# Conditioning weights tiled by rows instead of by columns

## What was changed

A group's four tiles hold 256 rows each, over all 1024 columns of the piece, instead of 256 columns over all rows. The products of a tile no longer wait for the other tiles, and TensorE itself counts each of a group's first three tiles as used when its products are done; ScalarE counts only the fourth. The order of the products (row chunk k, then quarter) is the same as before. On the host the weights are laid out to match.

```
         def ada_pe_products(pe, q, b, banks=2):
             if q >= banks:
                 pe.wait_ge(s_mod, q - banks + 1)
             for j in range(QUAD):
                 tile_in(pe, ada_tile(q, j))
-            ws = [tile(ada_tile(q, j), k=KC, c=256) for j in range(QUAD)]
-            for k in range(KC):
-                for j in range(QUAD):
-                    mm = pe.matmul(bank(b, 256)[32 * j:32 * j + 32], SC[:, k, :], ws[j][:, k, :],
-                                   start=k == 0, stop=k == KC - 1)
+                w = tile(ada_tile(q, j), a=2, g=QUAD, c=256)
+                for a in range(2):
+                    k = 2 * j + a
+                    for g in range(QUAD):
+                        mm = pe.matmul(bank(b, 256)[32 * g:32 * g + 32], SC[:, k, :], w[:, a, g, :],
+                                       start=k == 0, stop=k == KC - 1)
+                if j < QUAD - 1:
+                    mm.then_inc(w_used, 1)
             mm.then_inc(s_ada, 1)

         def ada_act(act, q, b):
             act.wait_ge(s_ada, q + 1)
-            act.sem_inc(w_used, QUAD)
+            act.sem_inc(w_used, 1)
...
     for l in range(2):
-        for n, t in enumerate(tiles_of(f["ada_w"][l])):
+        for n, t in enumerate(f["ada_w"][l].reshape(QUAD, 2, P, 6, QUAD * 256).transpose(3, 0, 2, 1, 4).reshape(-1, P, TILE)):
             w[ada_tile(6 * l + n // QUAD, n % QUAD)] = t
```

## What the kernel has to compute

```
def ada_mod(cond, w, b):
    mod = jax.nn.silu(cond) @ w + b
    return [m[:, None, :] for m in jnp.split(mod, 6, axis=-1)]
...
        sc1, scl1, gc1, sc2, scl2, gc2 = ada_mod(cond_ctx, ada_w[l], ada_b[l])
        sl1, sll1, gl1, sl2, sll2, gl2 = ada_mod(c, ada_w[l], ada_b[l])
        hc = modulate(rmsnorm(xc, norm_mix[l]), sc1, scl1)
        hl = modulate(rmsnorm(xl, norm_mix[l]), sl1, sll1)
        ... mixer (gated linear attention and windowed attention, or RWKV-7) ...
        xc = xc + gc1 * oc
        xl = xl + gl1 * ol
        ... mixture of experts, modulated and gated by the other three pieces ...
```

## Baseline

| | before |
|---|---|
| median of three runs | 1774.97 us (1774.42 to 1775.5) |
| the profiled execution: span | 1774.6 us |
| PE (matmul) busy | 1595.2 us, 90% |
| PEld (weight load) busy | 1175.2 us, 66% |
| DVE busy | 581.8 us, 33% |
| ACT busy | 450.8 us, 25% |
| weight stream | 272 loads of 1024 KB, median 6.7 us from issue to landing |
| HBM read | 304.35 MB |

### Profiler output for the unedited kernel

The page is one execution under the profiler, slowest core; times in us unless marked ns, Lnnn a source line. Parts: engine busy times, 40 slices in busy tenths (PEclk is TensorE's granted clock), DMA queues, the critical chain, the costliest instruction groups (busy, mean ns, idle before and its releaser), DMA issues. The chain is left out here.

```text
span 1774.6 us, 34902 instructions
## 1 busy us (share of the span) xinstructions
PE 1595.2 (90%) x14350; PEld 1175.2 (66%) x14351; DVE 581.8 (33%) x1456; ACT 450.8 (25%) x1044; POOL 265.4 (15%) x260
## 2 busy tenths in 40 slices
PE   2899877879999999959998898988879899999997
PEld 1454555448887777735557777777755687778885
DVE  2003572242111111350215667666542411111115
ACT  1213552221000000030126656566331210000001
POOL 0000040001000000110045445455410200000010
PEclk9898888899999999979999989899889999999999
DMA  7432646627887888912210000000004578888882
GB/s 316 153 110 79 281 196 255 252 108 300 323 321 303 317 321 323 377 49 95 99 44 4 6 5 6 6 5 6 6 18 176 226 304 306 322 322 322 311 345 84
DMA packets 54037, 328.33 MB, mean 185 GB/s; under 512 B 6646, under 2 KB 10038, under 8 KB 18712
## 3 DMA queue, kind: packets, MB, share of 16 engines
q1 hardware_dynamic: 43632, 290.07, 42.9%
q0 software_dynamic: 5184, 18.88, 2.7%
q10 hardware_dynamic: 5096, 17.58, 2.5%
HBM read 304.35 MB, written 22.16 MB: 184 GB/s over the span
## 5 line engine op out<-in xcount | busy, mean ns | idle before, releaser
L1403 PEld LDWEIGHTS ps<-arena,ring 128*128 128x128 f32 x4096 | 462.1, 192 | 18.0 <-issue 16.5
L1403 PE MATMUL ps<-arena,ring 128*128 (+1 forms) x4096 | 462.1, 275 | 3.0 <-DVE arena L1514 1.9
L1418 PE MATMUL ps<-ring,arena 128*96 128x512 f32 x512 | 225.3, 592 | 0.0
L296 PE MATMUL ps<-HT,ring 128*128 128x384 f32 x544 | 182.5, 499 | 15.2 <-PEq L362 8.2
L1463 ACT ACTIVATE arena<-ps 128x96 f32<-128x96 f32 x128 | 32.2, 251 | 613.2 <-PE ps L1403 613.0
L296 PEld LDWEIGHTS ps<-HT,ring 128*128 128x128 f32 x544 | 106.2, 196 | 91.2 <-issue 22.5
L1539 DVE TENSOR_TENSOR arena<-arena,ps 128x96 f32<-128x96 f32 x128 | 32.5, 254 | 407.5 <-ACT arena L1463 407.5
L1418 PEld LDWEIGHTS ps<-ring,arena 128*96 128x96 f32 x512 | 81.0, 163 | 118.2 <-issue 118.2
L1584 POOL DMA_INDIRECT arena<-moe_rows,arena x12 | 11.5, 956 | 611.5 <-DMA moe_rows<-arena 608.4
L296 PE MATMUL ps<-arena,ring 128*128 128x384 f32 x256 | 85.8, 499 | 18.9 <-DVEq L1985 18.9
L1551 DVE COPY arena<-ps 96x512 f32<-96x512 f32 x64 | 44.0, 687 | 172.1 <-PE ps L1418 171.6
(11 more groups left out here) (346 smaller groups left out, 2046.5 us busy)
## 6 DMA issues: line engine op xcount, KB each, us to landing
ring<-wstream SPq DMA_DIRECT2D x272, 1024.0 KB, 6.7
moe_rows<-arena ACTq DMA_DIRECT2D x28, 384.0 KB, 6.4
arena<-moe_tokens POOLq DMA_DIRECT2D x12, 512.0 KB, 8.7
moe_rows<-arena ACTq DMA_DIRECT2D x4, 512.0 KB
consts<-cst ACTq DMA_DIRECT2D x1, 1655.0 KB, 17.2
XT<-xT ACTq DMA_DIRECT2D x1, 1536.0 KB, 11.2
yT<-HT SPq DMA_DIRECT2D x3, 384.0 KB, 3.2
arena<-wa SPq DMA_DIRECT2D x1, 1024.0 KB, 5.1
```

The costliest lines, as they stand in the source:

```text
L296: mm = pe.matmul(bank(m % 8), w[:, k, m % 2 * P:m % 2 * P + P], rhs[:, k, :], start=k == 0, stop=k == KC - 1)
L1403: mm = pe.matmul(bank(f % 2, CAP, CAP * w), wt[:, k, f % 2 * P:f % 2 * P + P], tokens_of[u](k), start=k == 0, stop=k == KC - 1)
L1418: mm = pe.matmul(bank(4 + j, 512)[0:CAP], HIDG[:, f, :], wt[:, f, :], start=f == 0, stop=f == 3)
```

## Measured

Faster: a run takes 1.3% less time than it did.

| | before | after |
|---|---|---|
| median, us (runs beside each other) | 1774.7 (1773.91 to 1775.5) | 1753.9 (1752.56 to 1754.85) |
| the profiled execution: span, us | 1774.6 | 1750.8 |
| PE busy, us | 1595.2 | 1587.1 |
| DVE busy, us | 581.8 | 582.4 |
| ACT busy, us | 450.8 | 450.7 |

The ratio is 0.9874, with a 95% interval from 0.9862 to 0.9886: 20.8 us faster, against 15.5 forecast and a range whose lower end was 1755.5.

What follows compares the result with a forecast made beforehand. The prediction took the weight stream to bound the kernel in two places and the matmul engine elsewhere. It summed 1774.97 - 7 (start) - 8 (gated-linear-attention stage) to about 1759.5 us, range 1755.5 to 1764.

Steps and rivals of the forecast that it cites:

- the mechanism: Conditioning groups: slots come free one by one, the queue stays full, and only the last tile's quarter of products follows its landing.
- the two stages: The start, groups 0 and 1 up to the modulation, about 7 us saved; the gated-linear-attention stage, about 8 us saved.
- the way to the end: Expert matmuls behind the two stages wait only 3.0 us in total, so the gain reaches the end, about 1759.5 us.
- The modulation should start near 37: about 7 us saved.: Start: group 1's last tile lands near 33, products end near 35, modulation starts near 37 instead of 44.20.
- Ends near 307 instead of 315.3; about 8 us saved, kept through the last group.: Gated-linear-attention stage: first wait vanishes, about 6 us; next group, stream-paced at roughly 3.3 us a tile, ends near 307.
- The way to the other side: Projections after the start: dribbling products keep the clock lower, some 20 us more, ending at 1780 us; slower given 0.02.
- The expert matmuls wait only 3.0 us, so the gain reaches the end: Expert matmuls behind the attention stage: only 3.0 us of waits in total, so both savings, 7 and 8 us, reach the end.

## Review

### Why the prediction was right in kind and too small

The kernel went from 1774.7 to 1753.9 us. The main cause of the 20.8 us is that the weight stream no longer stops while a conditioning group is multiplied (427 GB/s from 24 to 32 us, against 147 before), and that only the products of the last tile are left when that tile lands. Both halves count: with slots given back one by one but the products waiting for all four tiles, the kernel gained 12.8 us; with products as tiles land but all four slots given back together, 12.4 us; with both 20.8; with the new layout and neither half, nothing (ratio 0.9998, interval 0.998 to 1.0016). They do not simply add, since in the gated-linear-attention stage each half alone already removes part of the same wait (7.75 and 5.9 us alone, 10.25 with both).

The prediction had the mechanism, the two stages and the way to the end right. The step that failed is its sum. It took 7 us for the start, where the rows show 9.3; 8 us for the gated-linear-attention stage, where they show 10.25; and nothing for the output projection behind that stage, where they show 1.7.

- **"The modulation should start near 37: about 7 us saved."** The modulation of the tokens, the first work that needs the first two groups, started at 34.9 instead of 44.2, 9.3 us saved. The last tile of the second group was put at 33 us, its own products at 1.4 us, and what follows was rounded up twice. With the change in the first two groups alone, that tile is waited for until 32.25 us and its products take 1.07 us; from the end of the products to the modulation it is 1.6 us, as before the change (42.6 to 44.2). The prediction's own numbers without the rounding, 33 + 1.4 + 1.6 = 36.0, would have given 8.2 us; the rest is the tile that came 0.75 us earlier and the quarter that was 0.3 us shorter.
- **"Ends near 307 instead of 315.3; about 8 us saved, kept through the last group."** From the start of group 8 (counted from 0) to the end of group 10 it was 30.98 us before and 295.94 - 273.77 = 22.17 after: 8.8 saved, close to the forecast. The pace of the stream had been reckoned at 3.3 us a tile, from a stretch that holds the hole (a DMA share of 0.71); the last two tiles of group 10 then came 2.74 us apart. Behind that group another 1.4 us went, which the prediction did not have. Two blocks of the program end there, and in the program SyncE issues the loads that stand in a block before it leaves the block. Before the change four loads were issued after the products of group 10, until 317.63 us, when the other engines had been done since 316.69; and four more after the last group's, for 2.00 us. After the change two were left at the last group's end, and the first of them was issued before the last product was done (308.62 us):

```profile
328.50 2.00 SPq L271 DMA_DIRECT2D ring<-wstream  x4
```

```profile
307.82 1.24 SPq L271 DMA_DIRECT2D ring<-wstream  x2
```

The matmuls of the norm behind the first of these ends waited 3.13 instead of 3.99 us, and the output projection behind the second 0.53 instead of 1.51 us; 0.4 us of that was lost to slower matmuls between. Both waits are as short (3.13 and 0.53 us) in the other kernel that gives the slots back one by one, and 3.96 to 4.34 and 1.48 to 1.62 us in the four kernels that give them back together.
- **Missing: the output projection.** Taken as unchanged, it took 41.52 instead of 43.20 us. Its first 2 us ran at a granted clock of 0.50 before and of 1.00 after. The wait for the block's end is where they differ: in the four kernels that give the last group's slots back together PE had been idle 1.48 to 1.62 us just ahead of the projection, which took 43.07 to 43.20 us; in the two that give them back one by one it had been idle 0.53 us, and it took 41.52 us in both. That the longer pause is what lowers the clock was not tried by itself, and a pause is not enough: with products early and slots given back together, PE waited 2.72 us for the last tile at the start, and the products behind it ran at 1.00. Why the clock differs stays open.
- **The way to the other side**, that products dribbling in would keep the clock low in the projections that follow, did not come about. The products of the first group did run slowly (1.93 us for a quarter, against 3.66 us for a whole group at its fastest), but all save the last quarter lay under the landings. The first projection, its last narrow product included, took 143.64 - 42.47 = 101.2 us, against 101.4 before, at a mean granted clock of 0.97 both times; its first 8.2 us ran at 0.66, against 0.63 before.
- **"The expert matmuls wait only 3.0 us, so the gain reaches the end"** held: the same 3.0 us after, and with the first two groups changed alone the 9.3 us of the start were 9.2 us at the end.

With 9.3, 10.25 and 1.7 in place of 7, 8 and 0 the sum would have been 1774.97 - 21.2 = 1753.8, against 1753.9 measured. All three errors had the same sign, and their sum, 6.2 us, is more than the 4 us that the range left below the forecast.

### What to carry to other kernels

Where several tiles of a ring make one result, cut them along the dimension that is summed, so that each can be used up alone: then the first slots are free while the last tile is still on its way, and only one tile's work is left when it lands. Look for the hole in the stream, not at the engine's mean: here the queue stood at a share of 0.70 over the 15 us that set the start, in a kernel whose matmul engine was 90% busy. And ask what the queue still has to issue when a stage ends: a batch of returned slots there costs its issue time, and here what followed the longer pause also opened at the lower clock.

### What the runs showed of the hardware

The clock of the output projection, view by windows, first after the change, then with products as tiles land but all four slots given back together (A:B, length, busy us of each engine, granted clock, DMA share, GB/s):

```profile
310.19:312.19 2.00, 2.00 (x6) 1.21 (x7) 0.00 (x0) 1.24 (x1) 0.00 (x0) 1.00 1.01 426
312.19:316.19 4.00, 4.00 (x14) 2.40 (x13) 0.57 (x2) 0.00 (x0) 0.00 (x0) 1.00 1.01 424
```

```profile
317.16:319.16 2.00, 2.00 (x3) 1.14 (x4) 0.00 (x0) 1.24 (x1) 0.00 (x0) 0.50 1.01 426
319.16:323.16 4.00, 4.00 (x12) 2.34 (x11) 0.00 (x0) 0.00 (x0) 0.00 (x0) 0.85 1.02 430
323.16:327.16 4.00, 4.00 (x14) 2.33 (x13) 0.74 (x2) 0.52 (x1) 0.00 (x0) 1.00 0.79 330
```

In the same first 2 us the engine got 6 matmuls done at the clock of 1.00 (2.4 GHz), and 3 at 0.50 (1.2 GHz), behind pauses that differ by 1 us. The loss was 1.6 us of 43.1. The Trainium skill, "TensorE: Matmul & The Clock Gate", Part 1, says that the throttled state is the default and activity releases it; the rows agree in that the low level stands right behind the pause and is gone within the busy stretch that follows (0.50, 0.85, then 1.00). A pause alone does not fix the level: in that same kernel the 16 matmuls behind a wait of 2.72 us ran at 1.00 and took 1.07 us.

The granted clock of the view is no sure guide at the start of the execution. After the change each quarter of the first group took 1.93 us with a granted clock of 1.00 in the view. Elsewhere in the same trace a quarter took 1.07 us at 1.00 and 1.94 us at 0.50, so the time of those first products is that of the lower level.
